# MLP of a two-layer decoder step: up projection by seven quarter products instead of eight, down projection slab by slab

## The diff under test

Groups 2 to 7 of each MLP treat a slab of the up projection as a product of 2x2 blocks: two blocks of output features, two halves of the inner dimension, two halves of the tokens. It is formed from seven products of blocks instead of eight (the Winograd form of Strassen's scheme). The seven combinations of activations (`XF`, split into `XH` and `XL`) are made once per layer, with the norm's gain and factor applied, during groups 0 and 1. The combinations of weights are made for each slab in `raw`: `ehi` and `elo` hold the split of three blocks as they are, `whi` and `wlo` that of the four combinations. VectorE puts the seven products together from PSUM into `tt`; ScalarE applies ReLU and squares. In all groups the down projection does both halves of the tokens for one slab and then for the next; in groups 2 to 6 the first slab is done in two passes over its inner tiles, and in group 7 the part of it that needs no second half of the activations is done ahead. In group 0 ScalarE copies the outputs of the down projection to `pj` instead of VectorE.

The diff, cut to its core:

```diff
+PLAIN = 2
+UNITS = 2 * (MLP_GROUPS - PLAIN)
...
+        def down_part(pe, bank, par, d, h, ks):
+
+            for k in ks:
+                mm = product(pe, ps[:, bank, 0:HALF], par, d * 4 + k, dhi[:, k, COLS[h]], dlo[:, k, COLS[h]],
+                             k == 0, k == 3)
+            return mm
...
+                if j % 8 == 0:
+                    pe.wait_ge(S["lo"], g * 4 + (SLAB0[name] + par + 5))
+                if j < 8:
+                    pe.wait_ge(S["u_ev"], g * 8 + (u0 + j + 1))
+                else:
+                    pe.wait_ge(S["d_ev"], g * 16 + (d0 + plain_bank(g, j) + 1))
+                down_part(pe, plain_bank(g, j), par, d, h, range(4)).then_inc(S["done"], 1)
...
+        def seven_pe(pe, g, par, name, L):
+
+            v = unit(g, par, L)
+
+            def part(n, q, wh, wl, t0):
+                for k in range(4):
+                    out = ps[:, (n + 7 * par) % 8, 0:HALF]
+                    pe.matmul(out, wh[:, par, t0 + k, :], XH[q][:, k, :], start=k == 0, stop=False)
+                    pe.matmul(out, wh[:, par, t0 + k, :], XL[q][:, k, :], start=False, stop=False)
+                    mm = pe.matmul(out, wl[:, par, t0 + k, :], XH[q][:, k, :], start=False, stop=k == 3)
+                mm.then_inc(S["q_p"], 1)
+            pe.wait_ge(S["lo"], g * 4 + (SLAB0[name] + par + 3))
+            for n, (q, wh, wl, t0) in enumerate(((B11, ehi, elo, 0), (T2, whi, wlo, 0), (T1, whi, wlo, 12),
+                                                 (T3, whi, wlo, 8), (B21, ehi, elo, 4), (B22, whi, wlo, 4),
+                                                 (T4N, ehi, elo, 8))):
+                if par == 0 and n < 6:
+                    pe.wait_ge(S["d_ev"], g * 16 + (128 * L - 5 + n))
+                elif par and n == 1:
+                    pe.wait_ge(S["s_u"], v * 7 - 1 + M0)
+                part(n, q, wh, wl, t0)
...
+        def fast_down_pe(pe, g, name, L):
+
+            d0, v = 128 * L, unit(g, 0, L)
+            pe.wait_ge(S["t_lo"], v * 2 + 2 + M0)
+            pe.wait_ge(S["lo"], g * 4 + (SLAB0[name] + 5))
+            for ks in (range(0, 2), range(2, 4)):
+                if ks[0]:
+                    pe.wait_ge(S["t_lo"], v * 2 + 4 + M0)
+                for j in range(8):
+                    if j in (1, 6, 7) and not ks[0]:
+                        pe.wait_ge(S["s_u"], v * 7 + (7 + {1: 5, 6: 6, 7: 7}[j]) + M0)
+                    mm = down_part(pe, turn(j), 0, j % 4, j // 4, ks)
+                    if ks[0]:
                         mm.then_inc(S["done"], 1)
-                        if beside:
-                            beside(m)
+            pe.wait_ge(S["lo"], g * 4 + (SLAB0[name] + 6))
+            for j in range(8, 16):
+                pe.wait_ge(S["d_ev"], g * 16 + (d0 + j - 7))
+                down_part(pe, turn(j), 1, j % 4, j % 8 // 4, range(4)).then_inc(S["done"], 1)
...
-            with pe.Fori(1, MLP_GROUPS - 1) as g:
+            for g in range(1, PLAIN):
                 up_pe(pe, g, name, L)
                 down_pe(pe, g, name, L)
-            up_pe(pe, MLP_GROUPS - 1, name, L)
+            pe.wait_ge(S["k_l"], 7 * L + 7 + M0)
+            with pe.Fori(PLAIN, MLP_GROUPS - 1) as g:
+                for par in range(2):
...
+            last_down_pe(pe, g, name, L, last)
...
+        def ext_hi(act, g, par, name, L):
+
+            v = unit(g, par, L)
+            if v is None or (isinstance(g, int) and g == PLAIN):
+                act.wait_ge(S["done"], DONE[name] + 24 * (PLAIN - 1) + 8)
+            else:
+                act.wait_ge(S["q_p"], v * 7 - 7 + M0)
+            act.wait_ge(RAW[par], g * 32 + (SLAB0[name] * 8 + 16))
+            act.activation(ehi[:, par, 0:8, :], raw[:, par, 0:8, :], ACT.Copy)
+            act.activation(ehi[:, par, 8:12, :], raw[:, par, 12:16, :], ACT.Copy).then_inc(S["e_hi"], 1)
+
+        def main_hi(act, g, par, name, L):
+
+            act.wait_ge(S["e_s"], unit(g, par, L) + 1 + M0)
+            split_hi(act, g * 2 + SLAB0[name] // 2, par)
+
+        def ext_lo(dve, g, par, L):
+
+            v = unit(g, par, L)
+            raw4 = lambda q: raw[:, par, 4 * q:4 * q + 4, :]
+            dve.wait_ge(S["e_hi"], v + 1 + M0)
+            dve.tensor_tensor(elo[:, par, 0:8, :], raw[:, par, 0:8, :], ehi[:, par, 0:8, :].bitcast(f32), ALU.subtract)
+            dve.tensor_tensor(elo[:, par, 8:12, :], raw4(3), ehi[:, par, 8:12, :].bitcast(f32), ALU.subtract)
+            dve.tensor_tensor(raw4(3), raw4(2), raw4(3), ALU.add).then_inc(S["e_lo"], 1)
+            dve.tensor_tensor(raw4(2), raw4(0), raw4(2), ALU.subtract)
+            dve.wait_ge(S["e_lo"], v * 2 + 1 + M0)
+            dve.tensor_tensor(raw4(0), raw4(3), raw4(0), ALU.subtract).then_inc(S["e_lo"], 1)
+            dve.wait_ge(S["e_lo"], v * 2 + 2 + M0)
+            dve.tensor_tensor(raw4(1), raw4(1), raw4(0), ALU.subtract).then_inc(S["e_s"], 1)
...
+            def quarter_hi(n):
+
+                act.wait_ge(S["k_f"], 7 * L + n + 1 + M0)
+                if n == T3:
+                    act.wait_ge(S["done"], DONE[name] + 24 * (PLAIN - 1) + 8)
+                act.activation(XH[n][:, :, :], XF[n][:, :, :], ACT.Copy).then_inc(S["k_h"], 1)
...
+            for j in range(16):
+                act.wait_ge(S["done"], DONE[name] + 8 + j + 1)
+                act.activation(pj[:, j // 8 * 4 + j % 4, COLS[j % 8 // 4]], ps[:, j % 8, 0:HALF], ACT.Copy)\
+                   .then_inc(S["d_ev"], 1)
...
+            def seven(g, par):
+                v = unit(g, par, L)
+                act.wait_ge(S["q_p"], v * 7 + 1 + M0)
+                act.wait_ge(S["t_lo"], v * 2 - 2 + M0)
+                act.activation(tt[:, par, 0, :], ps[:, 7 * par, 0:HALF], ACT.Copy).then_inc(S["s_1"], 1)
+                for n in range(2):
+                    act.wait_ge(S["s_u"], v * 7 + (7 if n else 5) + M0)
+                    act.activation(quad(par, n), quad(par, n), ACT.Relu).then_inc(S["t_a"], 1)
+                    act.wait_ge(S["t_a"], v * 2 + 1 + n + M0)
+                    act.activation(pairs(dhi, par, n), quad(par, n), ACT.Square).then_inc(S["t_h"], 1)
+                    act.activation(quad(par, n), quad(par, n), ACT.Square).then_inc(S["t_q"], 1)
+
+            def fast(g, last):
+                seven(g, 0)
+                act.wait_ge(S["q_p"], unit(g, 0, L) * 7 + 7 + M0)
+                split_hi(act, g * 2 + (SLAB0[name] // 2 + 1), 0)
+                seven(g, 1)
+                act.wait_ge(S["q_p"], unit(g, 1, L) * 7 + 7 + M0)
...
+                for par in range(2):
+                    ext_hi(act, g + 1, par, name, L)
+                    act.wait_ge(S["done"], fast_done(g, name) + (8 * par + 8))
+                    main_hi(act, g + 1, par, name, L)
+            with act.Fori(PLAIN, MLP_GROUPS - 1) as g:
+                fast(g, False)
...
+            def quarter_lo(n):
+                dve.wait_ge(S["k_h"], 7 * L + n + 1 + M0)
+                dve.tensor_tensor(XL[n][:, :, :], XF[n][:, :, :], XH[n][:, :, :].bitcast(f32), ALU.subtract)\
+                   .then_inc(S["k_l"], 1)
...
-                dve.wait_ge(S["done"], g * 24 + (DONE[name] + 8 + m + 1))
-                out = pj[:, m % 8, COLS[m // 8]]
-                if first:
-                    dve.tensor_copy(out, ps[:, m % 8, 0:HALF]).then_inc(S["d_ev"], 1)
-                else:
-                    dve.tensor_tensor(out, ps[:, m % 8, 0:HALF], out, ALU.add).then_inc(S["d_ev"], 1)
...
+            def scaled(dst, kk, h):
+
+                for k in range(4):
+                    ins = dve.scalar_tensor_tensor(XF[dst][:, k, :], hT[:, 4 * kk + k, COLS[h]],
+                                                   gn[:, L, 2, 4 * kk + k:4 * kk + k + 1], r_in[:, h], ALU.mult, ALU.mult)
+                return ins
...
+            def y(done, j, bank, blk, h):
+                dve.wait_ge(S["done"], done)
+                out = pj[:, blk, COLS[h]]
+                dve.tensor_tensor(out, ps[:, bank, 0:HALF], out, ALU.add).then_inc(S["d_ev"], 1)
...
+            def seven(g, par, beside):
+                v = unit(g, par, L)
+                bank = lambda n: ps[:, (n + 7 * par) % 8, 0:HALF]
+
+                def part_lo(n):
+                    dve.wait_ge(S["t_h"], v * 2 + 1 + n + M0)
+                    dve.wait_ge(S["t_q"], v * 2 + 1 + n + M0)
+                    dve.tensor_tensor(pairs(dlo, par, n), quad(par, n), pairs(dhi, par, n).bitcast(f32), ALU.subtract)\
+                       .then_inc(S["t_lo"], 1)
+                def plus(n, out, add, after=0):
+                    dve.wait_ge(S["q_p"], v * 7 + n + 1 + M0)
+                    if after:
+                        dve.wait_ge(S["s_u"], v * 7 + after + M0)
+                    dve.tensor_tensor(out, bank(n), add, ALU.add).then_inc(S["s_u"], 1)
+                beside()
+                dve.wait_ge(S["s_1"], v + 1 + M0)
+                plus(1, U2[:, :], tt[:, par, 0, :])
+                plus(2, U4[:, :], U2[:, :], 1)
```

(235 more changed lines are left out.)

14 lines of the change are left out of this document (8 added, 6 removed).

## The program it belongs to

```python
def _mlp(x, w_up, w_down):
    h = jax.nn.relu(x @ w_up)
    return (h * h) @ w_down
...
        hp = hp + _rms(_mlp(_rms(hp, g[2]), w_up[layer], w_down[layer]).astype(dt), g[3])
        hs = hs + _rms(_mlp(_rms(hs, g[2]), w_up[layer], w_down[layer]).astype(dt), g[3])
```

## Baseline

| | before |
|---|---|
| median of 3 runs | 1629.42 us (1624.68 to 1629.62) |
| profiled execution, span | 1624.6 us |
| TensorE matmul, busy | 1565.5 us (96%), 12,414 matmuls |
| TensorE weight load, busy | 1415.0 us (87%) |
| VectorE, busy | 882.4 us (54%) |
| ScalarE, busy | 598.8 us (37%) |
| the chain that ended last | TensorE 81%, VectorE 10%, ScalarE 3%, DMA 3% |

### One profiled run, no edit

One profiled execution on the slowest core, in us unless ns is written; L12 is line 12 of the kernel. 1 busy time (PEld: TensorE's weight loads), 2 busy tenths in 40 slices (PEclk: granted clock), 3 DMA queues, 4 the chain that ended last, 5 costly groups with the idle time before them and its releaser, 6 DMA issues.

```text
span 1624.6 us, 31527 instructions
## 1 busy us (share of the span) xinstructions
PE 1565.5 (96%) x12414; PEld 1415.0 (87%) x12414; DVE 882.4 (54%) x1578; ACT 598.8 (37%) x959; POOL 94.8 (6%) x173
## 2 busy tenths in 40 slices
PE   7899999999989999999999999999999999999996
PEld 6788986444469999999999989988899999999995
DVE  5555564557535644444443756877666443544445
ACT  5222324554525432222232734354554232222324
POOL 0000002324220000000000000000000000000000
PEclk9999999999999999999999999999999999999998
DMA  5312228899762122221222311223321222322211
GB/s 184 105 69 89 88 85 298 309 331 360 260 252 87 70 104 69 87 101 56 101 77 78 113 56 54 104 83 114 130 104 53 105 77 77 103 77 77 103 52 57
DMA packets 50602, 195.14 MB, mean 120 GB/s; under 512 B 7405, under 2 KB 9614, under 8 KB 36690
## 3 DMA queue, kind: packets, MB, share of 16 engines
q1 hardware_dynamic: 35938, 139.49, 24.4%
q0 software_dynamic: 14576, 54.41, 8.8%
HBM read 182.19 MB, written 11.68 MB: 119 GB/s over the span
## 4 chain that ended last, share of the span: by engine, by line
PE 81%; DVE 10%; ACT 3%; DMA 3%; issue 1%; SPq 1%; POOLq 0%; POOL 0%; DVEq 0%; ACTq 0%
PE ps L311 23%; PE ps L313 22%; PE ps L312 22%; DMA kbuf<-in_k_cache_dram 2%; DVE wlo L300 2%; PE ps L1353 2%; SPq L1332 1%; PE ps L1380 1%; ACT whi L296 1%; PE ps L1588 1%; DVE s0b L2369 1%; PE ps L1546 1%; PE ps L1492 1%; PE ps L416 0%; DMA raw<-in_weights_dram 0%
## 5 line engine op out<-in xcount | busy, mean ns | idle before, releaser
L311 PE MATMUL ps<-xhi,whi 128*128 128x280 f32 x2112 | 625.9, 296 | 22.8 <-DVE wlo L520 11.1
L313 PE MATMUL ps<-xhi,wlo 128*128 128x280 f32 x2112 | 618.5, 293 | 0.0
L312 PE MATMUL ps<-xlo,whi 128*128 128x280 f32 x2112 | 617.4, 292 | 0.0
L311 PEld LDWEIGHTS ps<-xhi,whi 128*128 128x128 f32 x2112 | 400.5, 190 | 32.3 <-issue 18.8
L312 PEld LDWEIGHTS ps<-xlo,whi 128*128 128x128 f32 x2112 | 400.0, 189 | 0.5
L313 PEld LDWEIGHTS ps<-xhi,wlo 128*128 128x128 f32 x2112 | 400.2, 189 | 0.0
L300 DVE TENSOR_TENSOR wlo<-raw,whi 128x2048 fp32r<-128x2048 f32 x97 | 222.2, 2291 | 189.4 <-ACT whi L296 188.7
L296 ACT ACTIVATE whi<-raw 128x2048 fp32r<-128x2048 f32 x96 | 183.6, 1912 | 381.5 <-PE ps L313 381.5
L311 PE MATMUL ps<-dhi,whi 128*128 128x280 f32 x1024 | 299.1, 292 | 5.1 <-DVE wlo L300 4.6
L313 PE MATMUL ps<-dhi,wlo 128*128 128x280 f32 x1024 | 298.7, 292 | 0.0
L312 PE MATMUL ps<-dlo,whi 128*128 128x280 f32 x1024 | 297.9, 291 | 0.0
(11 more groups left out here) (412 smaller groups left out, 1425.0 us busy)
## 6 DMA issues: line engine op xcount, KB each, us to landing
raw<-in_weights_dram SPq DMA_DIRECT2D x98, 1024.0 KB, 4.8
kbuf<-in_k_cache_dram SPq DMA_DIRECT2D x128, 256.0 KB, 5.1
vbuf<-in_v_cache_dram POOLq DMA_DIRECT2D x128, 256.0 KB, 8.1
s0b<-in_gla_in_dram POOLq DMA_DIRECT2D x4, 1024.0 KB, 5.1
out_dram<-s0b POOLq DMA_DIRECT2D x4, 1024.0 KB, 6.3
hT<-in_x_dram SPq DMA_DIRECT2D x2, 1120.0 KB, 9.3
out_dram<-pj POOLq DMA_DIRECT2D x2, 1120.0 KB, 8.8
hT<-in_x_dram POOLq DMA_DIRECT2D x2, 1120.0 KB, 13.6
```

The costliest lines, as they stand in the source:

```text
L311: pe.matmul(out, whi[:, par, t, :], hi, start=first, stop=False)
L312: pe.matmul(out, whi[:, par, t, :], lo, start=False, stop=False)
L313: return pe.matmul(out, wlo[:, par, t, :], hi, start=False, stop=last)
```

## Forecast, written ahead of the run

TensorE was taken to set the pace in the MLP loop. 37 us of saved matmuls, less 8 us of loop waits and 3 us in the second plain groups, gave 26 us saved: 1603 us, range 1592 to 1615.

## Timing with the edit

Run time went down by 1.3%.

The changed kernel takes 1604.88 us, the median of four runs (1602.85 to 1611.87), beside 1627.95 us (1624.68 to 1629.62) for four runs of the kernel before. The ratio is 0.9866, with a 95% interval from 0.9841 to 0.9891: a gain of 1.3%, clear of the noise. The forecast was 1603 us, 1592 to 1615.

The account below looks back on a forecast made before the run.

Parts of the forecast that it names:

- 288 matmuls of 0.1284 us, 37.0 us: Up projection, six groups of two layers: 24 fewer matmuls per group, all on TensorE's path, saving 37.0 us.
- Waits in the loop: First eviction 12.7 to 13.9 us after the last quarter product, bank wanted at 12.3: some 8 us in ten groups.
- the 4.6 us for the next group: VectorE between slabs: low part on 1,024 + 512 columns and four 512-column combinations, some 4.6 us, twice a group.
- The forecast's case for a slower kernel: VectorE and ScalarE chain over 3.4 us late in each of ten groups: waits outweigh saving, 1635 us; slower 0.03.
- the other term: Second plain group of each layer: new VectorE work between evictions costs about 1.4 us each, 3 us.
- The second plain group: In each layer, the same VectorE work comes between evictions otherwise 0.38 us apart: about 1.4 us each, 3 us.
- the forming of the quarters: Making the activation quarters fits under the first two groups of each layer, with no cost in the sum.

## Afterwards

### Why the time came close to the forecast, and its waits did not

**The main cause.** The kernel became 23.1 us faster (1627.95 to 1604.88 us) because TensorE sets the pace of the MLP and 288 of its matmuls are gone. The up projection of a group fell from 24.64 to 21.68 us, 35.5 us over twelve groups. When one of the seven quarter products was computed twice, an eighth product for TensorE and nothing else, the changed kernel took 1643.56 us, and each pair of slabs 3.10 us longer, 37.2 us in all. The forecast said that 288 matmuls of 0.1284 us, 37.0 us, lie on the path in full: that step was right to within 1.5 us. VectorE rose from 45% to 71% of the loop and ScalarE from 28% to 38%, and TensorE has no wait there. That same run, with as many matmuls as the kernel before, is 16.6 us slower than it (1627.01 us beside it): this is what the rest of the change costs, where the forecast had 11 us.

**Waits in the loop: forecast 8 us, measured none.** The forecast let VectorE make the first eviction 12.7 to 13.9 us after the last quarter product, against the 12.3 us after which TensorE wants the bank. This is the chain in the changed kernel (timeline of VectorE; TensorE went from the products to the down projection at 647.90 us):

```profile
651.25 0.74 DVE L1066 TENSOR_TENSOR dlo<-tt,dhi 128x560 fp32r<-128x560 f32 x1 [2.07 <-ACT tt L954]
652.99 2.29 DVE L322 TENSOR_TENSOR wlo<-raw,whi 128x2048 fp32r<-128x2048 f32 x1 [1.00 <-ACT whi L318]
655.20 1.22 DVE L874 TENSOR_TENSOR elo<-raw,ehi 128x1024 fp32r<-128x1024 f32 x1
656.34 0.68 DVE L875 TENSOR_TENSOR elo<-raw,ehi 128x512 fp32r<-128x512 f32 x1
656.94 0.68 DVE L876 TENSOR_TENSOR raw<-raw 128x512 f32<-128x512 f32 x1
657.54 0.68 DVE L877 TENSOR_TENSOR raw<-raw 128x512 f32<-128x512 f32 x1
658.14 0.68 DVE L879 TENSOR_TENSOR raw<-raw 128x512 f32<-128x512 f32 x1
658.86 0.69 DVE L881 TENSOR_TENSOR raw<-raw 128x512 f32<-128x512 f32 x1
659.47 2.94 DVE L1057 TENSOR_TENSOR pj<-ps,pj 128x280 f32<-128x280 f32 x8
```

The first of eight evictions starts at 659.47 us and takes about 0.45 us: 12.0 us after the last product, 0.3 us in time. The order of the chain is the one forecast; its length was put 0.7 to 1.9 us too high. The parts that the forecast names (ReLU and two squares, the low parts of the activations and of a slab, and 4.6 us for the next group) make 9.7 us, with the measured 0.74 us for the first low part; the rest has no name in it, so which part was too long is open. Left out of the names are 1.3 us until ReLU starts, at 649.22 us, and a wait of 1.00 us for the slab's high part. The 4.6 us were too many: at the 1.2 us per 1,024 columns that the forecast used, 3,584 columns make 4.2 us, and the six operations run from 655.20 to 659.47 us, 4.3 us, as those of 512 columns mostly start 0.60 us apart and last 0.68 us each. The forecast's case for a slower kernel was this chain over 3.4 us late in each of ten groups: with the 3 us of the other term that would only cancel the saving, and the 1635 us given for it need some 4.0 us. That the margin is so thin was shown by delaying it: with two more operations of 1,024 columns in this chain TensorE waited 2.08 us in every iteration, and the kernel took 1637.53 us, beside 1608.54 us for the changed kernel in the same rounds.

The Trainium skill ("VectorE: DVE Perf Modes", in the section on the TRN2 errata) gives a float32 `tensor_tensor` add of N columns (N + 151) / 0.96 ns, which is 691 ns for 512 and, as an estimate, 1224 ns for 1,024. The trace agrees, with 0.68 to 0.69 and 1.22 us for the additions and subtractions above.

**The second plain group (group 1, still with eight products): forecast 3 us, measured 13.9 us.** The forecast saw that the first weight combinations stand between evictions there, and priced the wait at 1.4 us per layer; it was 5.3 us, and the stage 7 us longer. VectorE in the changed kernel, where the down projection began at 594.43 us:

```profile
600.58 2.29 DVE L322 TENSOR_TENSOR wlo<-raw,whi 128x2048 fp32r<-128x2048 f32 x1 [1.28 <-ACT whi L318]
602.79 0.44 DVE L1057 TENSOR_TENSOR pj<-ps,pj 128x280 f32<-128x280 f32 x1
603.15 1.31 DVE L1013 TENSOR_TENSOR XL<-XF,XH 128x1120 fp32r<-128x1120 f32 x1
604.38 0.80 DVE L1057 TENSOR_TENSOR pj<-ps,pj 128x280 f32<-128x280 f32 x2
605.10 1.32 DVE L1013 TENSOR_TENSOR XL<-XF,XH 128x1120 fp32r<-128x1120 f32 x1
606.33 0.80 DVE L1057 TENSOR_TENSOR pj<-ps,pj 128x280 f32<-128x280 f32 x2
607.05 1.22 DVE L874 TENSOR_TENSOR elo<-raw,ehi 128x1024 fp32r<-128x1024 f32 x1
...
611.31 1.15 DVE L1057 TENSOR_TENSOR pj<-ps,pj 128x280 f32<-128x280 f32 x3
```

The first eviction starts 8.4 us into the stage, behind the low parts of the last activations and of a weight slab; the forecast counted as if VectorE followed each output at once. Between the first evictions stand two low parts of the quarters, 1.31 and 1.32 us; the forecast put the forming of the quarters at nothing, as fitting under the first two groups. The combinations then run from 607.05 to 611.31 us, and the bank that TensorE wants at 606.7 us is the seventh one evicted. After that wait TensorE runs slowly; its busy time and granted clock (the number after the brackets) before, just after and later:

```profile
601.00:606.00 5.00, 5.00 (x41) 1.00 0.41 113
612.30:615.30 3.00, 3.00 (x13) 0.50 0.00 0
616.00:621.00 5.00, 5.00 (x41) 1.00 0.04 5
```

The granted clock of 0.50 is the level of 1.2 GHz. Some fourteen matmuls start 0.233 us apart instead of 0.1284, 1.5 us lost; this the forecast had not counted. The Trainium skill ("TensorE: Matmul & The Clock Gate", section "Back-to-back issue gap") puts the spacing of an isolated matmul of N columns at N / 1.2 ns at the low level and N / 2.4 + 2.5 ns at the high one; for 280 columns that makes, as an estimate, 233 and 119 ns. The trace agrees at the low level, with 0.233 us. At the high one this kernel's matmuls, each with a weight load beside it (778 to 779 in 100 us), have 128.4 ns, and the measurement decides. By the Trainium skill's 119 ns the 288 matmuls would be worth, as an estimate, 34.3 us.

With the last two low parts of the quarters and the first slab's combinations put behind the eighth eviction, and the second slab's combinations behind the last, this stage took 24.64 us at full clock and the kernel 1598.81 us, beside 1608.54 us for the changed kernel. So VectorE's order caused the wait. About half of the 7 us came back one group later, where group 2's down projection took 27.99 us instead of 24.66. In that run VectorE stood for up to 2.08 us at a time in group 2, so a lack of time on VectorE is not shown; which of the moved operations matters most no run took apart.

**Group 0 and the ends: forecast nothing, measured 2.3 us less and 4.2 us more.** With the down projection slab by slab, the second slab is wanted after eight outputs instead of four; a wait of 2.28 us for its low part is gone, and one of 1.1 us before the next up projection is new. In group 7 of layer 0 TensorE waits 4.6 us for an eviction that VectorE makes behind the update of the residual and the odd layer's first slab. VectorE in the changed kernel, where TensorE stands from 904.5 to 909.1 us:

```profile
904.59 2.29 DVE L322 TENSOR_TENSOR wlo<-raw,whi 128x2048 fp32r<-128x2048 f32 x1
...
908.48 1.51 DVE L1057 TENSOR_TENSOR pj<-ps,pj 128x280 f32<-128x280 f32 x4
```

After this wait too some fifteen matmuls start 0.233 us apart. A part is regained in the odd layer's projection, and 2.8 us stay; layer 1 has 1.3 us more at its end. These terms, and the 1.6 us of the loop's down projections, are read from the traces alone; no run took them apart.

**The sum.** 35.5 + 1.6 + 2.3 - 13.9 - 4.2 = 21.3 us where 37 - 8 - 3 = 26 us were forecast. The forecast costs come to 11 us, the measured changes beside the saved matmuls to 14.2 us net, but hardly any of that lies where it was forecast: 8 us of waits in the loop did not come, 10.9 us more than forecast in the second plain group and 4.2 us at the ends did, and 3.9 us were gained in group 0 and the loop's down projections. So the saving was understood, and the closeness of the total is in part luck. The medians differ by 23.1 us, a little more than the stages, and the kernel before was at 1627.95 us in these runs, 1.5 us under the median from which the forecast was counted; both bring 1604.88 us nearer to 1603 us.

### What to carry to other kernels

Matmuls that were taken out of a stretch in which TensorE never waits were worth nearly their whole spacing here (35.5 of 37.0 us), because the engines that gained work kept each bank's deadline, by 0.3 us; so count a deadline for each wait, not the engine's share of busy time. Where a loop has to be entered, look at the stage before it: there the first round of the new work meets the old one, and VectorE, at 71% in the loop, worked without a gap for the 5 us before the deadline that it missed. In estimating an eviction, begin from when that engine is free by its own order, not from when the output is ready.

### What was not expected of the hardware

After a wait of 5.3 us TensorE ran at a granted clock of 0.50 for over 3 us. After waits of 2.08 us, in the kernel with the two extra operations, the clock of the stage fell in the second and fourth of the five iterations of each layer (0.94 over one such stage, 28.56 us) and stayed at 1.00 in the first, third and fifth (27.02 us); the traces do not show what made the difference. TensorE's work ahead of the first down projection is the same in all these kernels, and yet their profiled executions came to the first down projection between 543.6 and 549.8 us; so differences of a few us between kernels are better read from the stages than from the span.
